# Attention in a hybrid decoder step: another order of the query tiles, and key preparations over four heads

## What was changed

The tiles are taken as 3, 7, 1, 11, 0, 15, 2, 14, 4, 13, 5, 12, 6, 10, 9, 8. A tile that needs fewer than four preparations has them at heads 1 to 3 of the tile ahead of it, one each, as before; a tile that needs four or more has them spread over heads 0 to 3. With this order the new key blocks are prepared for tile 3 (four, ahead of everything), tile 7 (during tile 3), tile 11 (during tile 1) and tile 15 (during tile 0), five preparations each time with the queries; every other tile has one, its queries. The SyncE loop may issue a load one place further ahead.

```diff
-TILES = list(range(1, NP, 2)) + list(range(NP - 2, -1, -2))
+TILES = [3, 7, 1, 11, 0, 15, 2, 14, 4, 13, 5, 12, 6, 10, 9, 8]
...
         def prepared(n):
             u, h = divmod(n, H)
-            return tile_raw[u + 1][h - 1:h] if h and u + 1 < NP else ()
+            if u + 1 == NP:
+                return ()
+            r = tile_raw[u + 1]
+            return r[h - 1:h] if 0 < h and len(r) < H else r[len(r) * h // H:len(r) * (h + 1) // H] if len(r) >= H else ()
...
-                while at < len(raw) and at - 4 <= tile_raw[u][-1]:
+                while at < len(raw) and at - 5 <= tile_raw[u][-1]:
                     load(at)
                     at += 1
```

## The program it belongs to

```python
SEQ = 2048; A_HEADS = 4; A_DV = 128; A_DQK = 64; Q_BLOCK = 128

def _diff_attend(q, k, v, q_pos, k_pos, lam):
    s = jnp.einsum('bqhmd,bshmd->bhmqs', q, k) * (A_DQK ** -0.5)
    mask = k_pos[None, :] <= q_pos[:, None]
    s = jnp.where(mask, s, -jnp.inf)
    p = jax.nn.softmax(s, axis=-1)
    w = p[:, :, 0] - lam * p[:, :, 1]          # two softmax maps per head
    return jnp.einsum('bhqs,bshd->bqhd', w, v)
```

## Baseline

| | before |
|---|---|
| median of 3 runs | 1596.12 us (1594.04 to 1598.6) |
| the profiled execution | 1590.81 us, span 1588.7 us, granted clock 0.98 |
| TensorE (PE) busy | 1507.8 us, 95% |
| VectorE (DVE) busy | 950.2 us, 60% |
| ScalarE (ACT) busy | 797.1 us, 50% |
| last matmul of the first pass starts | 893.90 us |
| first key transpose (L1234) | 904.10 us |
| first scores (L1248) | 909.27 us |
| last value product (L1274) | 1293.33 us |
| first transpose of the third pass (L1874) | 1303.03 us |

### Its profile

The page is one execution under the profiler, slowest core; times in us unless marked ns, Lnnn a source line. Parts: engine busy times, 40 slices in busy tenths (PEclk is TensorE's granted clock), DMA queues, the critical chain, the costliest instruction groups (busy, mean ns, idle before and its releaser), DMA issues. The chain is left out here.

```text
span 1588.7 us, 29416 instructions
## 1 busy us (share of the span) xinstructions
PE 1507.8 (95%) x11204; PEld 1214.3 (76%) x11204; DVE 950.2 (60%) x2639; ACT 797.1 (50%) x1112; POOL 450.6 (28%) x572
## 2 busy tenths in 40 slices
PE   6999999999999999999999789999999959999998
PEld 5788888877788888888888566777777737777776
DVE  4423212225677777777777489888888856544432
ACT  4334323334756656566556366656666643433320
POOL 2333233324244645645645200000000012322210
PEclk9999999999999999999999779999999979999999
DMA  8533443355411111111011422100000038865642
GB/s 303 215 127 113 159 159 133 112 193 191 154 35 61 35 41 61 34 41 61 35 41 35 148 85 81 54 27 15 14 15 15 21 122 284 271 195 190 216 156 68
DMA packets 83116, 171.49 MB, mean 108 GB/s; under 512 B 9378, under 2 KB 20386, under 8 KB 82978
## 3 DMA queue, kind: packets, MB, share of 16 engines
q1 hardware_dynamic: 82978, 169.63, 31.3%
HBM read 112.97 MB, written 56.62 MB: 107 GB/s over the span
## 5 line engine op out<-in xcount | busy, mean ns | idle before, releaser
L92 PE MATMUL h_banks<-h_w_hi,h_x_hi 128*128 128x512 f32 x1088 | 434.9, 400 | 22.5 <-DVE h_x_lo L676 14.3
L94 PE MATMUL h_banks<-h_w_hi,h_x_lo 128*128 128x512 f32 x1088 | 425.5, 391 | 0.0
L93 PE MATMUL h_banks<-h_w_lo,h_x_hi 128*128 128x512 f32 x1088 | 425.3, 391 | 0.0
L92 PEld LDWEIGHTS h_banks<-h_w_hi,h_x_hi 128*128 128x128 f32 x1088 | 205.5, 189 | 65.8 <-DVE h_x_lo L676 14.7
L94 PEld LDWEIGHTS h_banks<-h_w_hi,h_x_lo 128*128 128x128 f32 x1088 | 205.1, 188 | 43.5
L93 PEld LDWEIGHTS h_banks<-h_w_lo,h_x_hi 128*128 128x128 f32 x1088 | 205.6, 189 | 39.2
L145 POOL TENSOR_TENSOR h_stage_or_levels<-h_stage_or_levels,h_qk_or_hgrn 128x128 f32<-128x128 f32 x192 | 133.2, 694 | 234.4 <-ACT h_stage_or_levels L612 234.4
L1138 ACT ACTIVATE p_scores<-p_scores,p_nmx 128x256 f32<-128x256 f32 (+15 forms) x128 | 153.1, 1196 | 6.1 <-DVE p_nmx L1189 5.8
L1274 PE MATMUL p_ops<-p_V,p_WT 128*128 128x128 f32 x1088 | 147.1, 281 | 8.6 <-ACT p_WT L1147 8.4
L686 DVE TENSOR_REDUCE h_ss<-h_xs_sq_or_tok 128x8 f32<-128x512 f32 x34 | 21.7, 680 | 211.7 <-ACT h_xs_sq_or_tok L507 211.7
L1274 PEld LDWEIGHTS p_ops<-p_V,p_WT 128*128 128x128 f32 x1088 | 133.0, 193 | 15.7 <-ACT p_WT L1147 14.4
(11 more groups left out here) (220 smaller groups left out, 2605.8 us busy)
## 6 DMA issues: line engine op xcount, KB each, us to landing
h_stage_or_levels<-in_w_in SPq DMA_DIRECT2D x32, 512.0 KB, 6.1
h_xs_sq_or_tok<-in_xT SPq DMA_DIRECT2D x17, 512.0 KB, 5.9
h_qk_or_hgrn<-in_x SPq DMA_DIRECT2D x17, 512.0 KB, 6.0
tmp_xh_s<-h_x_hi SPq DMA_DIRECT2D x17, 512.0 KB, 3.6
tmp_xl_s<-h_x_lo SPq DMA_DIRECT2D x17, 512.0 KB, 4.8
h_x_hi<-tmp_xh_s SPq DMA_DIRECT2D x17, 512.0 KB, 3.7
h_x_lo<-tmp_xl_s SPq DMA_DIRECT2D x17, 512.0 KB, 4.6
f_xt<-in_x SPq DMA_DIRECT2D x16, 512.0 KB, 4.7
```

Of the source, the lines that this page charges most:

```text
L92: eng.matmul(out, x_hi[:, k, :], w_hi[:, k, :], start=(k == 0), stop=False)
L93: eng.matmul(out, x_hi[:, k, :], w_lo[:, k, :], start=False, stop=False)
L94: mm = eng.matmul(out, x_lo[:, k, :], w_hi[:, k, :], start=False, stop=(k == KD - 1))
```

## Expected

TensorE was taken to bound long tiles, VectorE to be nearly full in the climb and to bound long heads after short ones; -16 + 19 + 3 = +6 us gave 1602 us, range 1586 to 1614.

## On the chip

The kernel now needs 1.5% more time.

The changed kernel takes 1617.26 us (median of four, 1616.57 to 1621.42) against 1595.3 us of the kernel before in the same runs: a ratio of 1.0149, 95% interval 1.0126 to 1.0172. It is slower by about 22 us, and outside the predicted range. The profiled execution takes 1617.36 us, its span is 1615.2 us.

What follows compares the result with a forecast made beforehand.

Steps and rivals of the forecast that it cites:

- 16 us saved: Attention pass: most of the climb's 12 us and 4 us at the end, by preparations under TensorE-bound heads and a long last tile.
- 19 us for the jumps from short to long tiles: First heads of a long tile after a short one: 3 to 8 us idle at tiles 11, 15, 14; 1 to 3 at 13, 12.
- 3 us for five key preparations ahead of the first score: Start of the attention pass: five preparations instead of three before the first score add 3 us.
- the climb: Attention stretch where keys are also prepared: VectorE nearly full, TensorE estimated to lose 12 us over the 160 us from 930.
- the closing short tiles: End of the attention pass: TensorE loses 3.84 us in one slice, 4 us of which the new order saves.
- strongest other way: At the jumps: score banks and three-head lag absorb most, 5 us stay, time falls to 1588 us; faster was given 0.28.

## Afterwards

### Why the prediction was wrong

The changed kernel is slower by 1.49%, about 22 us, mainly because short tiles stand between long ones: with the same start, preparations and loads, the order with short tiles between long ones takes 1610.1 us and the order 3, 7, 11, 15, 14, 13, ... 0 takes 1593.5 us, which by the ratios to the kernel before is 0.94% or 15 us. A further 0.49%, 8 us (3.6 us in the profiled executions), come from a load issued too late. The order without jumps and with that load in time is left 0.06% above the kernel before.

The forecast was the right way and too small: 1602 us, +6, as the sum of 16 us saved, 19 us for the jumps from short to long tiles and 3 us for five key preparations ahead of the first score.

- **The term that failed: the 16 us saved.** It took TensorE's idle time in the climb (12 us) and in the closing short tiles (4 us) as lost to be won back by long strides, spread preparations and a long last tile. The 12 us were there: of the 160 us from 930 us TensorE was idle for 11.6, and its waits for freshly split keys and queries in the whole pass were 11.8 us. But with these strides and preparations, no short tile between long ones and the loads early enough, the time was 1.0006 of the kernel before, and these waits were still 11.2 us. As the later start of that order costs 5.2 us, about 4 us were saved in place of 12. What TensorE waits for there is the split's turn on VectorE, and regrouping does not shorten that: with VectorE's combination of the two maps cut to a quarter in the kernel before, the waits fell to 1.4 us and the time by 0.63%, 10 us. The 4 us at the end did come back: the changed kernel's last slices are full (20.00 of 20 us where the kernel before had 16.16). So about 8 us came back, not 16.
- **The jumps were sized about right, and for a reason that was half the story.** Forecast were 19 us; measured were 15 by the times and 18 by the profile, both with the 4 us from the end already taken off, so about 19 by the times. VectorE is full there, as forecast: in the 22.3 us from tile 15's first scores to its first own transposes it is busy for 21.36 us, TensorE for 16.68. But with VectorE made light in both kernels (it reads and combines only a quarter of each chunk but a tile's last) the gap between the orders went only from 22 to about 18 us, and with ScalarE alone light (exponentials of the last chunk only) also to 18. With both light it was 5 us, and those stand ahead of the first scores. The cost is a chain: VectorE's maximum, then ScalarE's 2.0 us exponentials of the long head, and behind them in ScalarE's queue the eviction of the short head's weights that TensorE wants next. In a long tile after a long one TensorE has a long head's transposes and values to do meanwhile; after a short one it has hardly any (read from the timeline, not tested by itself).
- **Missing: the late load, which the sum left out.** Tile 0's queries were loaded behind the store of tile 7 in SyncE's queue; TensorE waited 3.63 us and then ran at half the clock. One place more of look-ahead in the load loop brought 1.0149 down to 1.0100.
- **Missing: the clock.** The granted clock (1.00 is 2.4 GHz, 0.50 is 1.2 GHz), 0.99 to 1.00 from 930 to 1290 us in the kernel before, falls to a mean of 0.83 in the slices of 20 us from 970, 1030 and 1090 us. From 1034 to 1038 us, after waits of 1.50 and 1.16 us, it was 0.50, and the same matmuls took 0.63 us in place of 0.39; from 1040 us it was 1.00 again. TensorE's busy time in the attention pass rose from 367.4 to 373.6 us with the same work. The Trainium skill, page "TensorE: Matmul & The Clock Gate", section "A second HAM failure mode: psum-queue depth-cycling", tells of a kernel whose TensorE idles briefly between groups of matmuls as it cycles through PSUM banks, so that its clock swings between the two levels. This trace agrees in that the clock swings where short waits, one of them for a score bank, stand between matmuls (0.50 and back to 1.00 within 10 us); that the cycling through banks is the cause is not shown here.
- **The 3 us for the start were 5.2.** With five preparations the first scores start 20.6 us after the last matmul of the first pass, with three 15.4. An order that starts with tile 1 and three preparations was no faster for it (1.0017 against 1.0006 for a start with tile 3), as it lost as much to later key blocks and the slow clock.
- Put together: 4 us saved in the climb, 4 at the end, 19 lost at the jumps, 5 at the start and 8 by the late load make +24 by the ratios, where the medians have +22 and the forecast had +6.
- The forecast's strongest other way, that four score banks and a lag of three heads absorb the jumps, is refuted: four jumps put alone into the kernel before cost 0.74%.

What stays open is how the 22 us divide exactly between jumps, start and late load: the intervals of the ratios are 0.1 to 0.3% wide to either side, and the profiled executions and the medians differ by a few us. The clock's share of the jumps wasn't measured by itself.

### What to carry to other kernels

Where step n makes one stage of a tile and step n-3 another in the same instruction streams, put tiles of like length next to each other: a short tile is no filler for a long one, as each engine then does a long stage beside a short one and waits, first for one engine and then for the next in the chain. Idle time in a climb isn't won back by regrouping the preparations if what TensorE waits for there is each one's turn on another busy engine: regrouped, the waits were 11.2 us against 11.8, and with less work on that engine 1.4. And when a queue is turned around for one engine, turn what feeds it as well: in the changed kernel the eviction alone ahead cost 33 us, the eviction together with its transposes about nothing (1.0171 against 1.0149), and in the kernel before, where tiles of like length follow each other, the two together took 0.37% off.

### What was not expected of the hardware

In the changed kernel the granted clock fell to 0.50 (1.2 GHz) at about 1034 us, though no wait just before it was longer than 1.50 us and matmuls stood between the waits. In an order with many short tiles at the start it was 0.50 until about 960 us, though TensorE was busy for 18.06 of 20 us in the slice from 930 us; busy time at the slow clock is itself stretched (0.63 us for the scores that take 0.39), so it does not show how much work is done.
